# Router logits from transposes of h, and a single-precision gather for the first two experts, in a one-core encoder block

## The edit

The gain of the second norm is folded into the router's weights (`rw`, scaled by VectorE once with `g2k`, a transposed copy of the gain). The transposes now take `h` as it comes out of each bank of the output projection, three of the four groups between the projection's products or right behind them, the last behind the first tile's router products. The router has the tokens as stationary operand and 32 columns as the moving one, so that its result needs no turn back; the reciprocal of the root mean square and the bias are applied to the logits afterwards. `hn` itself is made in two steps, by GpSimd (times the gain) and ScalarE (times the reciprocal). The gather for the first two experts reads `hn` in fp32 with an fp32 selection (`selF`), and the split into three bf16 parts moves behind it.

```diff
-        resid = [sh(10240, 1024), sh(8192, 1024)]
+        resid = [sh(10240, 1024), sh(11264, 1024)]
+        selF = sh(13824, 256).rearrange("p (t s) -> p t s", t=2)
+        logit = sh(14080, 64).rearrange("p (t e) -> p t e", t=2)
...
+            sp.dma_start(rows[48:56, :], norm2_g[0].rearrange("(c p) -> c p", p=P)).then_inc(in_name["rows"], 16)
...
+            def turn_h(t, w):
+
+                wait_drained(pe, f"wo{t}{w}")
+                g = f"th{t}{w}"
+                bk = begin(g)
+                for c in range(4):
+                    mm = pe.transpose(bk[:, c * P:(c + 1) * P], xh[:, t, w * 512 + c * P:w * 512 + (c + 1) * P], ident)
+                end(mm, g)
...
                             end(mm, f"wo{t}{h}")
+                            if 2 * t + h:
+                                turn_h(*divmod(2 * t + h - 1, 2))
...
-            def turn_hn(t):
-
-                pe.wait_ge(hn_ready, t + 1)
-                for i in range(2):
-                    g = f"th{t}{i}"
-                    bk = begin(g)
-                    for k in range(4):
-                        kk = 4 * i + k
-                        mm = pe.transpose(bk[:, k * P:(k + 1) * P], hn[:, t, kk * P:(kk + 1) * P], ident)
-                    end(mm, g)
-
-
-            for g in ("wo00", "wo01", "wo10", "wo11"):
-                wait_drained(pe, g)
+            pe.wait_ge(rw_ready, 1)
+            bk = begin("lg")
+
+            def router(t, half):
+
+                wait_drained(pe, f"th{t}{half}")
+                for k in range(4 * half, 4 * half + 4):
+                    mm = pe.matmul(bk[:, t * NE:(t + 1) * NE], hnT[:, k, t * P:(t + 1) * P], rw[:, k, :], start=(k == 0), stop=(k == 7))
+                return mm
+
+            router(0, 0)
+            router(0, 1)
+            turn_h(1, 1)
+            router(1, 0)
+            end(router(1, 1), "lg")
+
             pe.wait_ge(pad_rows, 1)
             pe.wait_ge(b1_placed, 192)
             pe.wait_ge(pads_ready, 1)
             for b in range(4):
                 mm = pe.matmul(ps[:, b, :], zlhs[:], b1p[:, 0:512], start=True, stop=False, skip_group_check=True)
             mm.then_inc(comb, 1)
...
-            pe.wait_ge(in_name["rw"], 16)
-            bk = begin("lg")
-            for half in range(2):
-                for t in range(2):
-                    wait_drained(pe, f"th{t}{half}")
-                for c in range(4):
-                    k = 4 * half + c
-                    mm = pe.matmul(bk[c * NE:(c + 1) * NE, 0:T], rw[:, k, :], hnT[:, k, :], start=(half == 0),
-                                   stop=(half == 1), skip_group_check=True)
-            end(mm, "lg")
-
-            wait_drained(pe, "lg")
-            bk = begin("lt")
-            for t in range(2):
-                mm = pe.matmul(bk[:, t * NE:(t + 1) * NE], lgT[:, t * P:(t + 1) * P], tab[:, C_ID4:C_ID4 + NE],
-                               start=True, stop=True)
-            end(mm, "lt")
...
+            def gather_first(half, bank=tbk):
+
+                for k in range(4):
+                    kk = 4 * half + k
+                    for t in range(2):
+                        first_col = kk // 2 * 2 * P + kk % 2
+                        mm = pe.matmul(bank[:, k * P:(k + 1) * P], hn[:, t, first_col:first_col + 2 * P - 1:2],
+                                       selF[:, t, :], start=(t == 0), stop=(t == 1))
...
+            gather_first(0)
...
+                        for t in range(2):
+                            pe.wait_ge(lo_ready[t], 1)
...
+            for t, w in ((0, 0), (0, 1), (1, 0)):
+                square_h(t, w)
+                take_h(t, w)
+            square_h(1, 1)
...
+            act.wait_ge(h_rstd, 1)
+            for t in range(2):
+                for w in range(2):
+                    act.wait_ge(hg_ready, 2 * t + w + 1)
+                    part = hn[:, t, w * 512:(w + 1) * 512]
+                    act.activation(part, part, ACT.Copy, scale=stat[:, 56 + t:57 + t]).then_inc(hn_ready, 1)
...
             take_turn(gathered(0, 1), 2, 6)
+            second_part(0)
+            second_part(1)
...
+            v.tensor_tensor(rw, rw, g2k[:].unsqueeze(2).to_broadcast([P, KD, NE]), ALU.mult).then_inc(rw_ready, 1)
...
+            wait_filled(v, "th11")
+            drains(v.tensor_copy(hnT[:, 4:8, P:2 * P], ps[:, BANK["th11"], :].rearrange("p (k t) -> p k t", k=4)), "th11")
...
-            for t in range(2):
-                v.scalar_tensor_tensor(hn[:, t, :], xh[:, t, :], stat[:, 56 + t:57 + t], g2b, ALU.mult, ALU.mult).then_inc(hn_ready, 1)
...
-            for t in range(2):
-                take_parts(v, t)
...
+            for t in range(2):
+                ins = v.scalar_tensor_tensor(logit[:, t, :], ps[:, BANK["lg"], t * NE:(t + 1) * NE], stat[:, 56 + t:57 + t],
+                                             rbias[:], ALU.mult, ALU.add)
...
-            select(0, 0)
-            select(1, 1).then_inc(sel_ready, 1)
+            for e in range(2):
+                for t in range(2):
+                    ins = v.tensor_scalar(selF[:, t, e * SLOTS:(e + 1) * SLOTS], iota0, rankm[:, t, e:e + 1], None, ALU.is_equal)
+            ins.then_inc(sel_ready, 1)
...
             overflow_list()
+            for t in range(2):
+                take_parts(v, t)
...
+            pool.wait_ge(in_name["g2b"], 16)
+            for t in range(2):
+                for w in range(2):
+                    wait_drained(pool, f"wo{t}{w}")
+                    half = slice(w * 512, (w + 1) * 512)
+                    pool.tensor_tensor(hn[:, t, half], xh[:, t, half], g2b[:, half], ALU.mult).then_inc(hg_ready, 1)
+                    pool.wait_ge(hg_ready, 2 * t + w + 1)
```

More of the change, by code:

```diff
@@ L123 @@
 BANK |= {"wo00": 0, "wo01": 1, "wo10": 2, "th00": 4, "th01": 5, "wo11": 3, "th10": 6, "th11": 7,
-         "lg": 4, "lt": 5, "rk": 6, "lp": 5, "ls": 4}
+         "lg": 4, "rk": 6, "lp": 5, "ls": 4}
 ORDER = list(BANK)
@@ L184, in hybrid_block @@
         onehot = sb("onehot", [P, NLIST], BF16)
-        rbias = sb("rbias", [P, 1])
+        rbias = sb("rbias", [P, NE])
+        g2k = sb("g2k", [P, KD])
         mark = sb("mark", [P, 8])
@@ L227, in hybrid_block @@
         vtok = ring[:, m7 + 1536:m7 + 1792].rearrange("p (t n) -> p t n", t=2)
-        rows = ring[0:48, m7 + 1792:m7 + 1920]
+        rows = ring[0:56, m7 + 1792:m7 + 1920]
         frow = ring[0:4, m7 + 1280:m7 + 1280 + FHID]
-        fvec = ring[0:FHID, m7 + 1968:m7 + 1972]
-        vecT = ring[:, m7 + 1920:m7 + 1968]
+        fvec = ring[0:FHID, m7 + 1976:m7 + 1980]
+        vecT = ring[:, m7 + 1920:m7 + 1976]
         m8_ = 8 * SLOT
@@ L288, in hybrid_block @@
         rw = dft[:, 512:768].rearrange("p (k e) -> p k e", k=8)
-        lgT = dft[:, 768:1024]
         filled = [sem(f"bank_filled{b}") for b in range(8)]
@@ L331, in hybrid_block @@
         h_ss = sem("h_sumsq")
+        h_rstd = sem("h_rstd")
         h_var = sem("h_var")
         h_std = sem("h_std")
-        hn_ready = sem("hn_ready")
+        hg_ready, hn_ready = sem("h_times_gain"), sem("hn_ready")
+        rw_ready = sem("router_scaled")
         hi_ready, mid16_ready = sem("hi_ready"), sem("mid16_ready")
@@ L526, in _ @@
                 load_unit(n)
-            sp.dma_start(rbias[0:NE, :], router_b[0].unsqueeze(1)).then_inc(in_name["rb"], 16)
+            sp.dma_start(rbias[:], router_b.partition_broadcast(P)).then_inc(in_name["rb"], 16)
             wait_filled(sp, "ib3")
@@ L604, in _ @@
                         end(mm, f"uT{i}")
-            pe.wait_ge(in_name["rows"], 32)
+            pe.wait_ge(in_name["rows"], 48)
             bk = begin("vec")
-            end(pe.transpose(bk[:, 0:48], rows, ident[0:48, 0:48]), "vec")
+            end(pe.transpose(bk[:, 0:56], rows, ident[0:56, 0:56]), "vec")
             pe.wait_ge(in_name["fvec"], 64)
@@ L869, in _ @@
             mm.then_inc(comb, 1)
-            turn_hn(0)
-            turn_hn(1)
-            pe.wait_ge(in_name["rw"], 16)
-            bk = begin("lg")
-            for half in range(2):
-                for t in range(2):
-                    wait_drained(pe, f"th{t}{half}")
-                for c in range(4):
-                    k = 4 * half + c
-                    mm = pe.matmul(bk[c * NE:(c + 1) * NE, 0:T], rw[:, k, :], hnT[:, k, :], start=(half == 0),
-                                   stop=(half == 1), skip_group_check=True)
-            end(mm, "lg")
-            wait_drained(pe, "lg")
-            bk = begin("lt")
-            for t in range(2):
-                mm = pe.matmul(bk[:, t * NE:(t + 1) * NE], lgT[:, t * P:(t + 1) * P], tab[:, C_ID4:C_ID4 + NE],
-                               start=True, stop=True)
-            end(mm, "lt")
             pe.wait_ge(c16_ready, 3)
@@ L914, in gather @@
                                            sel[:, t, :], start=(t == 0 and a == 0), stop=(t == 1 and a == 2))
+                mm.then_inc(t_full, 1)
+            def gather_first(half, bank=tbk):
```

(56 more changed lines are left out.)

## The computation

```python
merged = g_hy * (y_hy @ w_hyena_up) + g_at * (y_at @ w_attn_up)
h = x + merged @ w_out
hn = h * rsqrt(mean(h * h) + EPS) * norm2_g
logits = hn @ router_w + router_b                # (256, 32)
top_val, top_idx = top_k(logits, 4)
gates = softmax(top_val)
for e in range(32):                              # each expert on the tokens that chose it
    xg = hn[tokens_of(e)]                        # gather
    a = xg @ w1[e] + b1[e]                       # 1024 -> 2048, even columns glu, odd columns lin
    y = swiglu(a) @ w2[e] + b2[e]                # 1024 -> 1024
    out[tokens_of(e)] += gate * y
out += h
```

## The kernel as it stood

| | |
|---|---|
| median of 3 executions | 1192.6 us (1191.37 to 1195.57) |
| the profiled execution: own time, span | 1194.19 us, 1192.3 us |
| busy: PE, PEld, DVE, ACT, POOL | 1069.5, 513.7, 354.7, 185.9, 35.7 us |
| HBM read | 434.19 MB, 365 GB/s over the span |
| chain that ended last | PE 62%, DMA 23%, DVE 8%, ACT 4% |

### Its profile

How to read it: one execution, slowest core, us unless ns; L and a number is a source line. 1 busy time by engine, 2 the same in 40 slices (tenths; PEclk the granted TensorE clock), 3 DMA queues, 4 the chain that set the end, 5 groups by cost and what they waited for, 6 DMA issues and landing times.

```text
span 1192.3 us, 14568 instructions
## 1 busy us (share of the span) xinstructions
PE 1069.5 (90%) x5828; PEld 513.7 (43%) x5829; DVE 354.7 (30%) x667; ACT 185.9 (16%) x273; POOL 35.7 (3%) x28
## 2 busy tenths in 40 slices
PE   6899999969998999899999989988999899889897
PEld 5766989843333333333333333333333333333332
DVE  5998654661212121212112121212121212121212
ACT  4423543430001011000100010001000100010000
POOL 1700001010000000000000000000000000000000
PEclk9999999979999999999999999999999999999999
DMA  9422559639999999999999999999999999999995
GB/s 292 151 77 71 177 136 331 266 148 413 426 426 425 427 426 426 427 425 428 424 428 424 428 425 427 426 427 427 425 428 424 428 425 428 424 428 425 428 425 212
DMA packets 63060, 436.19 MB, mean 366 GB/s; under 512 B 6825, under 2 KB 25338, under 8 KB 30202
## 3 DMA queue, kind: packets, MB, share of 16 engines
q1 hardware_dynamic: 62088, 433.68, 88.6%
q10 hardware_dynamic: 946, 2.17, 0.6%
HBM read 434.19 MB, written 1.05 MB: 365 GB/s over the span
## 4 chain that ended last, share of the span: by engine, by line
PE 62%; DMA 23%; DVE 8%; ACT 4%; issue 2%; DVEq 0%; SPq 0%; ACTq 0%
PE ps L935 26%; DMA ring<-in_expert_w 22%; PE ps L966 14%; PE ps L913 3%; PE ps L988 3%; ACT shared L1242 3%; PE ps L624 2%; PE ps L626 2%; PE ps L625 2%; PE ps L945 2%; DVE slot_parts L428 1%; PE ps L924 1%; DMA ring<-in_w_in 1%; DVE shared L1628 1%; PE ps L822 1%
## 5 line engine op out<-in xcount | busy, mean ns | idle before, releaser
L935 PE MATMUL ps<-ring,shared 128*64 128x512 f32 x2048 | 450.0, 593 | 20.4 <-DMA ring<-in_expert_w 20.4
L935 PEld LDWEIGHTS ps<-ring,shared 128*64 128x64 f32 x2048 | 146.2, 137 | 305.9 <-issue 257.6
L966 PE MATMUL ps<-ring,shared 128*64 128x512 f32 x1024 | 228.3, 599 | 11.5 <-ACT shared L1242 11.5
L1628 DVE TENSOR_SCALAR shared<-ps 128x512 f32<-128x512 f32 x32 | 22.1, 692 | 429.7 <-PE ps L935 429.7
L1252 ACT ACTIVATE shared<-shared 128x512 f32<-128x512 f32 x32 | 20.2, 630 | 754.8 <-DVE shared L1628 754.8
L966 PEld LDWEIGHTS ps<-ring,shared 128*64 128x64 f32 x1024 | 71.6, 137 | 149.5 <-issue 134.2
L1641 DVE COPY shared<-ps 64x512 f32<-64x512 f32 x32 | 21.9, 683 | 315.9 <-PE ps L966 315.9
L988 PE MATMUL ps<-shared 128*128 128x512 f32 x128 | 59.2, 605 | 12.5 <-DVE shared L1642 12.5
L913 PE MATMUL ps<-sel,shared 128*128 128x128 bf16 x816 | 53.7, 225 | 17.5 <-ACT shared L1242 16.2
L428 DVE TENSOR_TENSOR slot_parts<-ring,slot_parts 128x2048 fp32r<-128x2048 f32 x24 | 55.9, 2331 | 38.7 <-ACT slot_parts L1076 38.7
L624 PE MATMUL ps<-u_parts,slot_parts 128*128 128x256 f32 x224 | 65.0, 290 | 2.3 <-DVE slot_parts L1323 1.3
(11 more groups left out here) (241 smaller groups left out, 793.1 us busy)
## 6 DMA issues: line engine op xcount, KB each, us to landing
ring<-in_expert_w SPq DMA_DIRECT2D x128, 2048.0 KB, 29.3
ring<-in_expert_w SPq DMA_DIRECT2D x128, 1024.0 KB, 32.0
ring<-in_w_in SPq DMA_DIRECT2D x17, 1024.0 KB, 5.9
ring<-in_w_out SPq DMA_DIRECT2D x4, 1024.0 KB, 9.1
ring<-in_w_hyena_up SPq DMA_DIRECT2D x2, 1024.0 KB, 7.5
ring<-in_w_attn_up SPq DMA_DIRECT2D x4, 512.0 KB, 13.0
xh<-in_x SPq DMA_DIRECT2D x2, 512.0 KB, 3.7
out<-xh SPq DMA_DIRECT2D x4, 256.0 KB, 2.5
```

The lines of the kernel that those rows point to most:

```text
L935: mm = pe.matmul(hid[h * 64:(h + 1) * 64, b, :], cols[:, k, :], w[:, c * 512:(c + 1) * 512], start=False, stop=(k == 7), skip_group_check= ...
L966: mm = pe.matmul(ybk[h * 64:(h + 1) * 64, :], lhs, w[:, kk, wd * 512:(wd + 1) * 512], start=False, stop=(f == 7), skip_group_check=True)
L1628: v.tensor_scalar(glu, hid[:, :, 0::2], LIMIT, None, ALU.min).then_inc(glu_ready, 1)
```

## Expected

The prediction took the expert weight stream, hence the first expert's start, to set the end. Logits -0.7, VectorE -3.4, memsets -0.25 and gather +1.9 gave -2.4 us: 1190.2 us forecast, range 1187.0 to 1193.5 us.

## Measured

New time over old: 0.9954, so close to no change.

| | before | after |
|---|---|---|
| median of 6 executions | 1192.15 us (1191.26 to 1195.57) | 1187.31 us (1185.89 to 1190.74) |
| ratio, 95% interval | | 0.9954 (0.994 to 0.9968) |
| the profiled execution: own time, span | 1194.19, 1192.3 us | 1190.74, 1188.9 us |

The kernel is faster by 4.8 us by the medians, 5.5 us by the ratio. In a later comparison the unchanged kernel after took 1187.77 us (10 executions) against 1192.2 us, ratio 0.9967 (0.9955 to 0.9979). The profiled execution of after was the slowest of the six.

The account below looks back on a forecast made before the run.

Parts of the forecast that it names:

- the start of the first expert moves the end one to one: Start of the expert loop: whatever moves it moves the kernel's end by as much, since weights then arrive at 426 GB/s.
- VectorE freed of GpSimd's work: Behind the logits: cast from 1.56 to 0.2 us and comparisons from 2.42 to 0.4 us, 3.4 us saved.
- no longer waiting for three memsets: Ahead of the first gather: it no longer waits for three memsets, 0.25 us saved.
- The dearer first gather: First gather: 16 fp32 passes at 3.7 us, or 3.1 at full clock, against 2.72 in bf16; two halves cost 1.9 us more.
- about 248.6, against 249.3 now. That saves 0.7 us.: Projection end to logits: 238.7, plus four transpose groups at 0.92, router passes at 5.8 and scaled logits at 0.4 us.
- its 2.4: Whole kernel: the forecast saving in us, the sum -0.7 - 3.4 - 0.25 + 1.9.
- The strongest way to the other side: First gather: half clock and strided fp32 passes at 0.4 us add 5.4 us, giving 1195.6 us; slower by over 0.3%: 0.09.

## Review

### Why the prediction was right in direction and short by half

**The main cause.** The kernel became faster by 4.8 us (1192.15 to 1187.31) because the first expert's products begin that much earlier behind the output projection, for two reasons: the logits are ready sooner, since the transposes no longer wait for the norm (in the second profile of before they began 3.8 us behind the projection) and the logits need no turn back, and VectorE's steps behind the logits no longer wait for GpSimd's splitting. In second profiles of both kernels, in which the granted clock stayed full up to the logits, the stretch between them went from 22.4 to 17.5 us: 3.1 us fewer to VectorE's first maximum of the logits, 3.5 fewer from there to the first gather pass, and 1.7 more in the gather and what follows it. Each half stands out by itself too: with the new gather and the old router the kernel took 1190.8 us, in a comparison in which the kernel before took 1193.2 and the changed kernel with its gain loaded late 1187.7.

**That the start of the first expert moves the end one to one: right.** The prediction rested on the weight stream, which runs at 426 GB/s in the loop and stands idle before it since the ring is full. In eight profiles of six kernels, with first products from 255.7 to 263.8 us, the time from there to the end was 928.3 to 929.1 us.

**VectorE freed of GpSimd's work, forecast at 3.4 us, and 0.25 us for no longer waiting for three memsets: right in the first, half of it in the second.** The part from the maximum to the gather fell from 7.6 to 4.1 us. The cast went from 1.56 to 0.17 us and the comparisons from 2.42 to 0.49, together 3.3 us. From the last selection to the first gather pass it was 0.26 us and is 0.14, so the memsets were worth 0.12. With the new gather alone, and the old router, the same 3.4 us fell away. With two subtractions put back on GpSimd in that place, 2.2 us returned, and the comparisons took 2.12 us again, one of them 1.92 and the other its usual 0.28. The long one ended 0.15 us behind the GpSimd instruction beside it. The time of that kernel, 1188.4 us against 1187.7, does not show the loss clear of the noise; the timeline does. The Trainium skill, in "SBUF — State Buffer", section "SBUF: two separate sides", says that VectorE and GpSimd share one pair of SBUF ports as an exclusive lock: between a GpSimd instruction that reads SBUF and a VectorE instruction that has two SBUF inputs or runs in a two-port mode, the first to start holds it for its whole instruction. The rows agree: the subtraction of two SBUF operands beside GpSimd took 0.76 instead of 0.23 us, and the maximum, with one input, its usual 0.29. The cast of the indices also has one input and yet took 1.56 us beside GpSimd in the kernel before, against 0.16 with the new gather alone, so the number of inputs does not decide it alone. Whether the cast ran in such a mode no row shows.

**The dearer first gather, forecast at 1.9 us: near, by luck.** The second profiles differ by 1.7 us there, but 0.3 of that is the wait on the bias transfers described at the end, and only 1.4 the gather. The forecast priced both halves at half clock, 3.7 us against 2.72 in bf16. The first halves were like that (3.59 and 2.72 us). By the second the clock was back at full, and they took 2.13 and 1.61. Of 16 fp32 passes at full clock the prediction said 3.1 us; they took 2.13. Between the first profiles, where the bf16 gather ran at half clock to its end, the difference was only 0.6 us.

**The step that failed: "about 248.6, against 249.3 now. That saves 0.7 us."** The way from the projection to the first maximum of the logits was put at 9.9 us and took 5.9, where it had been 9.0: 3.1 us saved. Two prices were wrong, taken from rows at half clock or from too short a stream. I took each group of four transposes at 0.92 us, a quarter of 3.68 us. Those 16 transposes ran in a stretch with the granted clock at 0.50; among the projection's products the clock is 1.00 and a group takes 0.44 us, so four take 1.8 instead of 3.7. I took the 32 router passes at 5.8 us, between 5.0 and 7.4. The 5.0 came from four passes that took 0.63 us, start and end included, and the 7.4 from the transposes at half clock, 0.23 us each. In a stream at full clock 16 passes took 1.71 us, and the 32 took 3.6 us in a profile at full clock and 4.3 where the clock fell in the second tile. The first error is 1.9 us and the second 2.1.

Against this, the 249.3 us of before, the start that the prediction counted from, came from a dear execution itself. Its clock fell to 0.50 just ahead of the transposes. In a second profile of the same kernel it did not, and the transposes and the wide router passes took 2.29 and 1.07 us instead of 3.68 and 2.02. With idle TensorE time filled by products of zeros, the kernel before showed the same 2.29 and 1.07, and took 1191.8 us against 1193.2 (ratio 0.9993, 0.9983 to 1.0003, so no difference is shown). With the old router and the new gather the transposes took 3.32 us, again at half clock. So half clock is the cause of the price, and only some executions pay it: two of the four profiled with the old router. The prediction was 4.0 us too dear after and 1.7 too dear before. That makes 2.3 of the 2.5 us by which its 2.4 falls short of the 4.9 in the stretch.

The Trainium skill, in "TensorE: Matmul & The Clock Gate", section "What's actually happening", says that the array runs at either 1.2 or 2.4 GHz and that the moment of the change varies from run to run. The rows agree: the clock is 0.50 or 1.00 but for slices that hold a change, and two profiles of one kernel differed by 2.8 us in this stretch alone.

**The surplus of 2 us in the first pair of profiles** (6.9 us in the stretch, 4.8 in the median) was the clock again: the stretch was 2.7 us longer in the first profile of before than in the second, and 0.7 us longer after. The projection's later end after the change, 3.2 us, was not caused by the change: in a second profile it ended at 238.4 us, and with the added load taken out of the start the kernel took 1187.7 us, as with it. The first profile had the clock at 0.57 at 24 to 28 us and at 0.50 at 100 to 104 us, the second at 1.00 in both; a kernel with the old router that showed such dips ended its projection late too.

**The strongest way to the other side,** fp32 passes at 0.4 us each, did not come: at half clock the 16 passes of the first half took 3.6 to 3.8 us, 0.23 each, with a stationary operand read in steps of two columns, as much as each of the unstrided transposes at half clock.

### What to carry to other kernels

Read the granted clock beside every TensorE row before using its duration for work that will stand elsewhere: the same 16 transposes took 3.7 us behind an idle gap at half clock, 2.3 behind the same gap at full clock, and 1.8 in four groups among other dense work at full clock. Where a stretch of a few microseconds decides, take a second profile of the unchanged kernel before trusting either its start or its end. And where VectorE waits in a chain of small steps, look at what GpSimd reads beside it: here one short VectorE step lost up to 1.9 us beside a GpSimd instruction of 2.2 us.

### What the runs showed that was not expected

The granted clock fell to 0.50 with TensorE busy throughout, in the first profile of after: 1.00 in the microsecond from 245 us, 0.66 from 246 and 0.50 from 247, behind the transposes and 16 narrow router passes. In the three other profiles with the new router it stayed at 1.00 there, and fell only in the idle time between the logits and the gather.

The next limit is already there. In the second profile of after, the first expert waits for the twelve transfers that place the second bias, which are issued only after the projection (7.6 us for issuing, 7.6 for the last to land):

```profile
247.25 7.62 DMA dft<-shared
```

The idle time in front of the first bias product was 1.08 us there, with the DMA as its releaser, instead of 0.77: 0.3 us so far. In that profile the whole chain from the projection's end to the first expert product runs through these transfers and no longer through router and gather. Anything that shortens the router or the gather further will meet this transfer first; that was not tried.
